# A norm's sum of squares: the adds on GpSimd in place of VectorE, in two stages of a decoder layer

## What was changed

VectorE no longer adds squares in mpre and f2pre (`fresh` is given there; in the first norm, f1pre, it is None and all stays). GpSimd does the same copies and adds, in the same order and with the same semaphores, in a new function `add_squares`: for mpre right behind the clearing of `rows` and ahead of the page loads, for f2pre as its last work. Two waits are new: before the copies of steps 0 and 4, GpSimd waits until the bank that held the sum for that half of `rpost` has been read. TensorE's own two squares stay.

```diff
@@ norm_in on VectorE
-                        if s - 1 not in SUMMED[norm]:
+                        if fresh is None:
                             dve.wait_ge(sq_written, SQ[norm] + s)
                             if k == 0:
                                 ins = nc.vector.tensor_copy(accq[:, cols], sq[:, n % 2, cols])
@@ GpSimd
+            def add_squares(norm):
+
+                for s, (k, cols) in enumerate(STEPS[norm]):
+                    if s in SUMMED[norm]:
+                        continue
+                    n = SQ_ADDED[norm] + s
+                    if s in (0, 4):
+                        pool.wait_ge(a_read, A.taken(f"{POST[norm]}{s // 4}"))
+                    pool.wait_ge(sq_written, SQ[norm] + s + 1)
+                    if k == 0:
+                        ins = nc.gpsimd.tensor_copy(accq[:, cols], sq[:, n % 2, cols])
+                    else:
+                        pool.wait_ge(sq_added, n)
+                        ins = nc.gpsimd.tensor_tensor(accq[:, cols], accq[:, cols], sq[:, n % 2, cols], ALU.add)
+                    ins.then_inc(sq_added, 1)
+
             pool.wait_ge(w_used, IN_U)
             nc.gpsimd.memset(rows[:], 0.0).then_inc(rows_clear, 1)
+            add_squares("mpre")
             pool.wait_ge(ptab_bounded, 1)
@@ GpSimd, at its end
+            add_squares("f2pre")
```

## The computation

```python
def rmsnorm(x, g):
    y = x * lax.rsqrt(jnp.mean(x * x, axis=-1, keepdims=True) + EPS)
    return y * g

f1 = swiglu(rmsnorm(x, norm_ffn1_pre), w_ffn1_gu, w_ffn1_down)
x = x + 0.5 * rmsnorm(f1, norm_ffn1_post)
mix, state = mixer(rmsnorm(x, norm_mix_pre), ...)   # begins with h @ w_in, the input projection
x = x + rmsnorm(mix, norm_mix_post)
f2 = swiglu(rmsnorm(x, norm_ffn2_pre), w_ffn2_gu, w_ffn2_down)
x = x + 0.5 * rmsnorm(f2, norm_ffn2_post)
```

## Baseline

| | us |
|---|---|
| median of 3 runs | 1311.47 (1311.44 to 1312.65) |
| the profiled execution | 1312.67 |
| its span, first to last instruction | 1311.0 |
| TensorE busy | 1287.2 |
| VectorE busy | 966.7 |
| ScalarE busy | 608.1 |
| GpSimd busy | 115.4 |

### Its profile

The page is one execution under the profiler, slowest core; times in us unless marked ns, Lnnn a source line. Parts: engine busy times, 40 slices in busy tenths (PEclk is TensorE's granted clock), DMA queues, the critical chain, the costliest instruction groups (busy, mean ns, idle before and its releaser), DMA issues.

```text
span 1311.0 us, 30461 instructions
## 1 busy us (share of the span) xinstructions
PE 1287.2 (98%) x11605; PEld 1242.4 (95%) x11605; DVE 966.7 (74%) x1858; ACT 608.1 (46%) x1154; POOL 115.4 (9%) x223
## 2 busy tenths in 40 slices
PE   9999999999999999999999999999999999999997
PEld 8999999999999989898999888989899999999996
DVE  5999999885588684655555666574899999988556
ACT  5445555653356254444445223334644555465323
POOL 0000000000002103443450000000000000000000
PEclk9999999999999999999999999999999999999999
DMA  4333323232245737877886322415232233332322
GB/s 157 106 107 109 107 98 124 96 98 95 75 186 185 228 109 220 245 231 237 240 250 234 126 87 107 163 42 213 100 130 97 101 106 114 109 106 97 95 83 103
DMA packets 93402, 180.85 MB, mean 138 GB/s; under 512 B 12681, under 2 KB 55690, under 8 KB 91210
## 3 DMA queue, kind: packets, MB, share of 16 engines
q1 hardware_dynamic: 73434, 157.79, 35.7%
q0 software_dynamic: 6144, 12.60, 3.4%
q10 hardware_dynamic: 13680, 8.53, 2.2%
HBM read 162.29 MB, written 16.57 MB: 136 GB/s over the span
## 4 chain that ended last, share of the span: by engine, by line
PE 85%; DVE 9%; ACT 2%; issue 2%; DMA 1%; ACTq 0%; SPq 0%; DVEq 0%
PE acc L1126 21%; PE acc L1212 17%; PE acc L1048 12%; PE acc L885 7%; PE bank_a L1126 6%; PE acc L1072 4%; PE acc L957 2%; PE bank_a L1313 2%; PE acc L1327 1%; PE bank_a L1282 1%; PE acc L1381 1%; PE acc L1349 1%; DMA w_raw<-in_w_gu 1%; PE acc L1103 1%; PE acc L1353 1%
## 5 line engine op out<-in xcount | busy, mean ns | idle before, releaser
L1126 PE MATMUL acc<-x_forms,pair_w 128*128 128x272 f32 x1728 | 273.1, 288 | 0.0
L1126 PEld LDWEIGHTS acc<-x_forms,pair_w 128*128 128x128 f32 x1728 | 244.3, 188 | 0.0
L1212 PE MATMUL acc<-x_hi,w_hi 128*128 128x272 f32 x656 | 197.7, 301 | 0.2 <-DVE gt L2883 0.2
L1212 PE MATMUL acc<-x_hi,w_lo 128*128 128x272 f32 x656 | 190.6, 291 | 0.0
L1212 PE MATMUL acc<-x_lo,w_hi 128*128 128x272 f32 x656 | 190.0, 290 | 0.0
L2408 DVE TENSOR_TENSOR w_lo<-w_raw,w_hi 128x1024 fp32r<-128x1024 f32 (+1 forms) x92 | 108.2, 1176 | 107.3 <-ACT w_hi L1661 107.0
L1661 ACT ACTIVATE w_hi<-w_raw 128x1024 fp32r<-128x1024 f32 (+1 forms) x92 | 93.0, 1018 | 106.5 <-PE acc L1212 36.9
L1212 PEld LDWEIGHTS acc<-x_hi,w_hi 128*128 128x128 f32 x656 | 123.6, 188 | 4.2 <-issue 2.4
L1212 PEld LDWEIGHTS acc<-x_lo,w_hi 128*128 128x128 f32 x656 | 123.7, 189 | 1.8 <-issue 0.7
L1212 PEld LDWEIGHTS acc<-x_hi,w_lo 128*128 128x128 f32 x656 | 123.4, 188 | 1.2 <-issue 0.7
L519 POOL DMA_DIRECT2D pg<-in_lat x192 | 103.1, 537 | 207.3 <-PE acc L1381 104.4
(11 more groups left out here) (466 smaller groups left out, 2882.0 us busy)
## 6 DMA issues: line engine op xcount, KB each, us to landing
w_pair<-in_w_gu SPq DMA_DIRECT2D x68, 512.0 KB, 4.3
w_raw<-in_w_in SPq DMA_DIRECT2D x44, 512.0 KB, 4.6
pg<-in_key_t SPq DMA_DIRECT2D x228, 96.0 KB, 2.8
w_raw<-in_w_dn SPq DMA_DIRECT2D x32, 448.0 KB, 3.3
pg<-in_lat POOLq DMA_DIRECT2D x192, 64.0 KB, 2.9
w_raw<-in_w_gu SPq DMA_DIRECT2D x20, 512.0 KB, 3.4
block_raw<-in_w_dn SPq DMA_DIRECT2D x32, 256.0 KB, 3.7
g_mid<-gt SPq DMA_DIRECT2D x17, 272.0 KB, 3.4
```

The costliest lines, as they stand in the source:

```text
L1126: ins = nc.tensor.matmul(bank, w[:, k * P:(k + 1) * P], v[:, k, :], start=start and k == 0 and term == 0, stop=k == KD // 2 - 1 and term == 2,
L1212: ins = nc.tensor.matmul(acc[0][:, a, 0:HT], w[:, i % 2, k * P:(k + 1) * P], v[:, k, a * HT:(a + 1) * HT], start=k == 0 and term == 0, sto ...
```

## Timing with the edit

New time over old: 1.0081, so slower.

The changed kernel takes 1322.87 us (median of 4 runs, 1321.01 to 1323.01), the kernel before 1312.06 us beside it (1311.44 to 1313.25): a ratio of 1.0081 [1.0069, 1.0094], 10.6 us more. The forecast was 7.0 us more. The profiled execution took 1323.01 us, its span is 1321.2 (1311.0 before).

The account below looks back on a forecast made before the run. TensorE, busy 98%, bounds the kernel, with VectorE slightly late in both stages. Whole steps 2.5, half-step adds 1.4 and copies 0.3 us, less 0.7 hidden, give 3.5 us a stage, 7.0 us more: 1318.5 us, range 1309.0 to 1326.0.

Parts of the forecast that it names:

- The sign and its reason: Both stages: slower, since GpSimd's adds and VectorE's operations with two SBUF inputs exclude each other; 7.0 us more, slower 0.68.
- rival C: Both stages: VectorE does not wait for GpSimd; 1.8 us less, 1309.7 us; chance 0.26.
- The order of service: Whether the exclusion fills each step's gaps first (7.0 us more) or GpSimd's waiting add goes ahead of VectorE (13 us more).
- rival B: Both stages: GpSimd's waiting add is served ahead of VectorE's next operation, end to end with its chain; + 13 us; chance 0.28.
- A: Both stages: exclusion fills each step's gaps first; a step lasts VectorE's work plus GpSimd's; + 7.0 us (2.5 to 12.5); chance 0.40.
- Whole steps: Steps covering columns of both halves: 3.24 us in place of 2.61, 0.63 us more, four times, 2.5 us a stage.
- Half steps: Half-width steps of each stage: 0.34 us more four times with an add, 0.15 us twice with a copy.
- What should have hidden some of it: Per stage, VectorE's 0.43 us wait for rpost's second half and some 0.3 us of the weight's low part hide loss.
- The queue of GpSimd: Only page loads stand behind the first stage's adds, starting at 411.75 us after its end at 404; moving costs nothing.
- the clock: Granted clock of 1.00 assumed in both stages; the forecast fails if it leaves 1.00 there.
- Nothing is doubled downstream: Second stage: the store of x and the next weight move about as far as TensorE; nothing added twice, nothing comes back.
- A's own: Range of the case where the exclusion fills each step's gaps first: 1314.0 to 1324.0 us.

Follow-up runs that it names:

- e5: Changed kernel with each GpSimd add replaced by two or three writes of its size and each copy by one, reading nothing: 1310.87 us, ratio 0.9995.
- e6: Changed kernel with whole steps' product and residual add taking their second input from a PSUM bank instead of SBUF: 1314.59 us, ratio 1.0018.
- e9: Changed kernel with GpSimd clearing a quarter of rows before each whole-step add of the first stage, instead of all rows ahead of the adds: 1318.64 us.
- e8: Changed kernel with GpSimd taking only the whole steps' adds (steps 8 to 11), VectorE keeping the half steps': 1317.74 us, ratio 1.0046.
- e7: Changed kernel with GpSimd taking only the half steps' copies and adds (steps 0 to 7), VectorE keeping the whole steps': 1315.91 us, ratio 1.0036.
- e3: Changed kernel with the first stage's GpSimd adds moved ahead of the clearing of rows and its wait for the stage before: 1321.02 us, ratio 1.0067.
- e1: Changed kernel with GpSimd adding squares in the first stage (input projection) alone, the second as before: 1316.71 us, ratio 1.0040.
- e4: Changed kernel with each GpSimd add replaced by a one-column write and each copy by a write of the half, squares left out: 1310.31 us, ratio 0.9987.

## Review

### Why the prediction was right, and where not

**The sign and its reason** were right: the exclusion of reads works in both directions, as the earlier trace rows showed for one of them. The other rests on 1.87 us against 0.72, and on e5 and e6. The opening says that the engines wait for each other through semaphores only; this wait is one without a semaphore, since the residual add had already begun., which spoke for rival C, had five elements read and thus told next to nothing.

**The order of service** was a step that failed, though it hardly shows in the time. The likeliest case had the exclusion fill the gaps of a step; the intervals show rival B instead: VectorE's other two intervals are unchanged (0.78, 0.70), and the add stands end to end with the chain. The distance alone hides that. By A's formula with the add's true length it is 1.97 + 1.41 = 3.38 us; by B's 2.24 + 1.41 = 3.65 less some 0.25 us by which the two overlap: the add begins 0.12 us ahead of the residual add, and the residual add is over 0.58 us behind the add, 0.14 less than its own 0.72 (1.41 us of add lengthen the step by 1.16). Measured: 3.40. The reason is not precedence, as B put it, but arrival: GpSimd's add is ready 0.12 us sooner in whole steps and 0.05 us in half steps, and in e9, where it is later, it waits. The section of the Trainium skill that the prediction drew on, "Who interferes with whom" on the page "SBUF — State Buffer", says that issue order decides who blocks, that a GpSimd instruction that only writes doesn't contend, and that a VectorE instruction with at most one input in SBUF, outside its two-port modes, doesn't either. Here e9 agrees with the first, e5 (0.72 us) with the second and e6 (0.71 us) with the third. The prediction quoted "whichever starts first" from there, but set its prices without asking which of the two would be ready first. For the copies of step 4 A's order was right: there both come up at once, GpSimd waits, and the step keeps its 1.45 us.

**The sizes.** GpSimd's adds take 0.76 and 1.41 us, taken as 0.69 and 1.27, within the bounds; a copy 0.41, taken as 0.50. Whole steps: four times 0.63 us, 2.5 us a stage, against 3.2 us in both stages (e8). In the second stage of the changed kernel that is two distances of residual adds longer by 0.79 us each, 1.15 us between the last residual add and its x_lo (952.57 to 955.26, against 943.68 to 945.22), and 0.35 us more from there to the final sum. The longer add makes most of the difference: with 1.41 us A's formula has 0.77 us a step, 3.1 us. Half steps: 0.34 us four times and 0.15 us twice, 1.7 us a stage, against 1.6 us in the second stage (e7). There step 3 takes 0.55 us more (2.02 in place of 1.47) and step 6 0.35 us more (2.10 in place of 1.75: in the kernel before, too, the product behind it is one of whole width).

**What should have hidden some of it** didn't: 0.43 us of wait for rpost and 0.3 us of the weight's low part were taken off each stage. The wait for rpost is 0.69 us in the second stage now, and the wait for the weight's low part was replaced by 0.9 us for y_mix. Without these 0.73 us a stage the sum would have been 8.5 us.

**The queue of GpSimd** was looked at on one side only. That the adds move past the page loads costs nothing, as predicted: the first load comes 10.74 us after the last add. But the adds themselves stand behind the clearing of rows, which waits for the stage before, and the square behind that, on ScalarE. The text named that ScalarE's squares wait for the adds and didn't ask when the first of them could start. TensorE waits 1.14 us longer for it (0.72 to 1.86), and the clock, which the text named only as a way to fail, costs 1.4 us right behind. At the end of the stage less is left of this: the first stage lost 0.4 us more than the second, which has neither, and without both the clearing ahead and the slow clock it is 0.30 us shorter (e3). What the queue costs by itself stays open, since e3's earlier adds collide with other operations.

**Nothing is doubled downstream**, as predicted. The chain that ended last, in the second stage, against the earlier trace rows:

```profile
954.84 8.56 DMA w_raw<-in_w_gu
```

The weight's transfer starts 10.04 us later than before (944.80) and takes the same time.

By stages: the first lost 5.2 us, in place of 3.5 (3.2 us whole steps; 2.0 us half steps, late start and clock together); the second 4.8, in place of 3.5 (3.2 us whole steps, 1.6 us half steps). The forecast's own sum with the measured lengths (1.41, 0.76 and 0.41 us) and nothing hidden is 4 x 0.77 + 4 x 0.41 + 2 x 0.06 = 4.8 us a stage, close to the second stage's 4.8, though single steps differ (0.55 and 0.35 us for the 0.41). In the number, then, two terms were mis-sized: the add was taken too short, and 0.73 us a stage was taken as hidden that was not. The result lies in the range, and in A's own, which reaches that far because of the add's upper bound. That it is nearer to B's 1324.5 than to A's 1318.5 is luck for B, whose 13 us were worked out with the shorter add and without the overlap.

### What to carry to other kernels

Before work is moved from one engine to another, look at what both read: a VectorE operation with two inputs in SBUF and a GpSimd operation that reads SBUF cost nearly the sum of their times (1.16 of 1.41 us came on top here), and here the relief of 1.7 us turned into a loss of 10.6. Ask on both sides of the new place in the queue: not only what the moved work holds up, but what holds up the moved work. Price an exclusion by who is ready first, to a tenth of a microsecond, and read it from the intervals between starts, not from the length of the step.

### What the runs showed of the hardware that I had not expected

- The one that waits does not lose its whole length: an add of 1.41 us lengthens a step by 1.16 us, since some 0.25 us overlap at the ends. The prediction's "for the whole instruction" is by so much too long. In e9 the same: the two held operations, product and x_lo, are 1.0 and 1.07 us longer, less than the add's 1.41.
- TensorE's granted clock fell to its lower level behind a pause of 1.86 us in the changed kernel, and stayed there for some 3.5 us. So it did in e1, e6 and e7, with the same pause and a granted clock of 0.70 to 0.80 from 384 to 388 us; in e4 and e5, with a pause of 1.78 us, in e3 (1.52 us) and in e9 (1.37 us) it stayed at 1.00. I take no limit from this.
